# A hybrid decoder step on one core: another order of eight weight places, and sample tokens turned whole

## The diff under test

Two things are changed. In the MoE stage the eight places are filled in the order 6, 2, 3, 4, 5, 0, 1, 7 and no longer 2, 3, 0, 1, 4, 5, 6, 7. And the 64 sample tokens of V, K, x and B are turned as one block of 64 rows by whole transposes, 19 turns per layer in the place of 22 and three late ones, and copied to a stage on partitions 0 to 63; from there small transfers, one for each sequence, move its eight rows to their partitions. GpSimd issues those of V and K behind the stores of the cumulated decays, those of x and B behind the scan's broadcasts of steps 3 and 5 and after the last projection; ScalarE issues those of the last x in step 7. The tiles that are moved into are cleared once at the start.

```diff
-    return (2, 3, 0, 1)[(q - Q_OUT) % 4] if q < Q_MOE else (2, 3, 0, 1, 4, 5, 6, 7)[(q - Q_MOE) % WIDER]
+    return (2, 3, 0, 1)[(q - Q_OUT) % 4] if q < Q_MOE else (6, 2, 3, 4, 5, 0, 1, 7)[(q - Q_MOE) % WIDER]
...
+        v_stage = states_out[0:NS, 0, 0:D]
+        x_stage = states_out[0:NS, 0, D:2 * D]
+        k_stage = states_out[0:NS, 1, 1536:1536 + RH * DK]
+        b_stage = states_out[0:NS, 1, 1536:1536 + G * N]
...
-            return L * 11 + i // 2 + 1
+            return L * (TURNS // 2 + (i % 2 == 0)) + i // 2 + 1
...
-                if t < 2:
-                    return pe.transpose(out, src[:, cols(t)], ident)
-                for j in range(4):
-                    own = TILE0[t] + j * DS
-                    mm = pe.matmul(out[32 * j:32 * j + DS, :], src[:, own:own + DS], ident, start=True, stop=True,
-                                   skip_group_check=True)
-                return mm
+                return pe.transpose(out[0:TOKN[t], :], src[:, tok(t)], ident)
...
-                for t in range(4):
+                for t in range(3):
...
-                def turn_late(i):
-
-                    if i < 2:
-                        for k in range(4):
-                            mm = turned_rows(psum[:, 2 + i, k * P:(k + 1) * P], xbc[:, 4 * i + k, :], 3)
-                    else:
-                        for g in range(G):
-                            mm = turned_rows(psum[:, 1, g * N:(g + 1) * N], xbc[:, 8 + g, :], 3)
-                    mm.then_inc(s_late, 1)
...
-                        if step == KD - 1:
-                            turn_late(0)
-                            turn_late(1)
...
-                            turn_late(2)
...
+                        pe.wait_ge(s_moved_vk, 256 * (L + 1))
...
+                        pe.wait_ge(s_moved_b, 128 * (L + 1))
...
-                    if nt < 12 or nt % 2 == 0:
-                        act.wait_ge(s_t, L * 22 + nt + 1)
-                        act.activation(dst, psum[:, 4 + nt % 4, 0:width], ACT.Copy).then_inc(s_tout[nt % 2], 1)
+                    if nt < 9 or nt % 2 == 0:
+                        act.wait_ge(s_t, L * TURNS + nt + 1)
+                        act.activation(dst, psum[0:n, 4 + nt % 4, 0:width], ACT.Copy).then_inc(s_tout[nt % 2], 1)
...
-                        turned(v_of[t][:, half * BANK:(half + 1) * BANK], BANK)
+                        turned((v_of[t] if t < 2 else v_stage)[:, half * BANK:(half + 1) * BANK], BANK, TOKN[t])
...
-                            late(0)
-                            late(1)
+                            for i in (13, 14):
+                                act.wait_ge(s_tout[i % 2], turned_by(L, i))
+                            for j in range(4):
+                                own = (4 + j) * DS
+                                act.dma_start(x_last[32 * j:32 * j + DS, :], x_stage[own:own + DS, :])\
+                                    .then_inc(s_moved_last, 16)
...
+                        act.wait_ge(s_moved_vk, 256 * (L + 1))
...
+                        act.wait_ge(s_moved_x, 64 * (L + 1))
+                        act.wait_ge(s_moved_last, 64 * (L + 1))
...
+                for i, dst in ((9, x_of[0][:, 0:BANK]), (11, x_of[1][:, 0:BANK]), (13, x_stage[:, 0:BANK]),
+                               (15, b_of[0]), (17, b_stage)):
+                    n, width = dst.shape
+                    if i == 17:
+                        dve.wait_ge(s_moved_vk, 256 * (L + 1))
+                    dve.wait_ge(s_t, L * TURNS + i + 1)
+                    dve.tensor_copy(dst, psum[0:n, 4 + i % 4, 0:width]).then_inc(s_tout[1], 1)
...
+                        if t == 1:
+                            dve.wait_ge(s_moved_x, 64 * (L + 1))
                         times_dt(t + 1)
...
-                        dve.wait_ge(s_lateout, L * 3 + 2)
+                        dve.wait_ge(s_moved_last, 64 * (L + 1))
                         times_dt(3)
...
+                    if t == 2:
+                        dve.wait_ge(s_moved_vk, 256 * (L + 1))
...
+            def move(dst, stage, gb, moved):
+
+                for j in range(4):
+                    own = (4 * gb + j) * DS
+                    pool.dma_start(dst[32 * j:32 * j + DS, :], stage[own:own + DS, :]).then_inc(moved, 16)
+
+            pool.memset(v_tok[:, 2, :], 0.0)
+            pool.memset(states_out[:, 1, 0:D + RH * DK], 0.0)
+            pool.memset(k_tok[:, 2, :], 0.0)
+            pool.memset(x_tok[:, 2, :], 0.0).then_inc(s_cleared, 1)
+            pool.wait_ge(s_cleared, 1)
...
+                for i in (4, 5):
+                    pool.wait_ge(s_tout[i % 2], turned_by(L, i))
+                for gb in range(GB):
+                    move(v_of[2 + gb], v_stage, gb, s_moved_vk)
+                pool.wait_ge(s_tout[0], turned_by(L, 8))
+                for gb in range(GB):
+                    move(k_of[2 + gb], k_stage, gb, s_moved_vk)
...
+                    if step == 3:
+                        for i in (13, 14):
+                            pool.wait_ge(s_tout[i % 2], turned_by(L, i))
+                        move(x_of[2], x_stage, 0, s_moved_x)
+                    if step == 5:
+                        pool.wait_ge(s_tout[1], turned_by(L, 17))
+                        move(b_of[2], b_stage, 0, s_moved_b)
+                pool.wait_ge(s_proj, (L + 1) * 45)
+                pool.wait_ge(s_moved_b, 128 * L + 64)
+                move(b_last, b_stage, 1, s_moved_b)
```

More of the change, by code:

```diff
@@ L353, in build @@
         s_wide = sem("s_wide")
-        s_late = sem("s_late")
-        s_lateout = sem("s_lateout")
+        s_cleared = sem("s_cleared")
+        s_moved_vk = sem("s_moved_vk")
+        s_moved_x = sem("s_moved_x")
+        s_moved_last = sem("s_moved_last")
+        s_moved_b = sem("s_moved_b")
         s_off = sem("s_off")
@@ L445, in build @@
         NNORM = 3
+        TURNS = 19
         gam = gammas()
@@ L723, in scores_cb @@
                     mm.then_inc(s_cb, 1)
-                for i in (20, 21):
+                for i in (TURNS - 2, TURNS - 1):
                     pe.wait_ge(s_tout[i % 2], turned_by(L, i))
@@ L795, in mixer @@
                     if i == 0 and t in (1, 2):
-                        if t == 2:
-                            pe.wait_ge(s_lateout, L * 3 + 2)
                         chunk_states(t - 1)
@@ L1395, in evac, with turned @@
                     n_evac += 1
-                def turned(dst, width):
+                def turned(dst, width, n=P):
                     nonlocal nt
-                    if nt < 12 or nt % 2 == 0:
-                        act.wait_ge(s_t, L * 22 + nt + 1)
-                        act.activation(dst, psum[:, 4 + nt % 4, 0:width], ACT.Copy).then_inc(s_tout[nt % 2], 1)
+                    if nt < 9 or nt % 2 == 0:
+                        act.wait_ge(s_t, L * TURNS + nt + 1)
+                        act.activation(dst, psum[0:n, 4 + nt % 4, 0:width], ACT.Copy).then_inc(s_tout[nt % 2], 1)
                     nt += 1
@@ L1411, in mixer @@
                     n_evac += 1
+                act.wait_ge(s_cleared, 1)
                 evac(dt_tmp[:, 5, :])
@@ L1428, in mixer @@
                     if c == 3:
-                        for t in range(4):
-                            turned(k_of[t], BANK)
+                        for t in range(3):
+                            turned(k_of[t] if t < 2 else k_stage, BANK, TOKN[t])
                     for cc in range(c * 3 // 2, (c + 1) * 3 // 2):
@@ L1443, in mixer @@
                             act.wait_ge(s_silu, (L + 1) * CC)
-                        turned(x_of[t][:, half * BANK:(half + 1) * BANK], BANK)
+                        turned((x_of[t] if t < 2 else x_stage)[:, half * BANK:(half + 1) * BANK], BANK, TOKN[t])
                 for t in range(3):
-                    turned(b_of[t], G * N)
-                act.wait_ge(s_t, L * 22 + nt + 1)
+                    turned(b_of[t] if t < 2 else b_stage, G * N, TOKN[t])
+                act.wait_ge(s_t, L * TURNS + nt + 1)
                 b = 4 + nt % 4
@@ L1454, in mixer @@
                 act.wait_ge(s_raw_free, L + 1)
[L1455 to L1460, removed]
                 for step in range(10):
@@ L1475, in mixer @@
                         if step == KD - 1:
-                            late(0)
-                            late(1)
-                    else:
-                        if step == KD:
-                            late(2)
+                            for i in (13, 14):
[4 more added lines that the diff above has]
+                                    .then_inc(s_moved_last, 16)
+                    else:
                         memory(1)
                     if step == 4:
+                        act.wait_ge(s_moved_vk, 256 * (L + 1))
                         act.wait_ge(s_cs, L * 2 + 1)
```

## The program it belongs to

```python
def trunk(x, pos0, mem_k, mem_v, conv_prev, ssm_prev, ret_prev, ...):
    for i in range(DEPTH):
        m, c_new, s_new, r_new = parallel_mixer(rmsnorm(x, norm_mix[i]), ...)
        x = x + m
        x = x + cross_attend(rmsnorm(x, norm_mem[i]), mem_k[i], mem_v[i], w_mq[i], w_mo[i])
        x = x + hier_moe(rmsnorm(x, norm_ffn[i]), ...)
...
    xbc, conv_new = causal_conv(xbc, conv_prev, conv_w, conv_b)      # in parallel_mixer
    xbc = jax.nn.silu(xbc)
    xs, Bm, Cm = jnp.split(xbc, [SSD_WIDTH, SSD_WIDTH + SSD_GROUPS * SSD_STATE], axis=-1)
...
    y_diag = jnp.einsum('bclgs,bcghls,bcsghp->bclghp', CB, Lmat, xdt)   # in ssd_scan
    chunk_states = jnp.einsum('bclgn,bclgh,bclghp->bcghpn', Bc, decay_to_end, xdt)
...
    o_intra = jnp.einsum('bchls,bcshe->bclhe', scores, v)            # in retention_chunkwise
    chunk_kv = jnp.einsum('bclhd,bclhe->bchde', k_end, v)
...
    for e in range(N_EXPERTS):                                       # in hier_moe
        a = jax.nn.silu(hf @ w_gate[e]) * (hf @ w_up[e])
        y = y + gates[:, e:e + 1] * (a @ w_down[e])
```

## Where the time went without the edit

| quantity | value |
|---|---|
| time, median of 3 runs | 1565.42 us (1564.32 to 1568.04) |
| profiled execution, its own time | 1559.88 us |
| its span, mean granted clock | 1558.1 us, 0.984 |
| PE busy | 1478.9 us (95%), 8096 instructions |
| PEld (weight load) busy | 928.4 us (60%) |
| DVE busy | 536.0 us (34%) |
| ACT busy | 264.9 us (17%) |
| POOL busy | 46.5 us (3%) |
| DMA | 396.18 MB, mean 254 GB/s |

### Profiler output for the unedited kernel

One profiled execution on the slowest core, in us unless ns is written; L12 is line 12 of the kernel. 1 busy time (PEld: TensorE's weight loads), 2 busy tenths in 40 slices (PEclk: granted clock), 3 DMA queues, 4 the chain that ended last, 5 costly groups with the idle time before them and its releaser, 6 DMA issues.

```text
span 1558.1 us, 19244 instructions
## 1 busy us (share of the span) xinstructions
PE 1478.9 (95%) x8096; PEld 928.4 (60%) x8096; DVE 536.0 (34%) x1136; ACT 264.9 (17%) x587; POOL 46.5 (3%) x78
## 2 busy tenths in 40 slices
PE   7999999899999989999999998998999999799997
PEld 5777668577766634444367776685776666344443
DVE  3323655571123412222224155536511423122212
ACT  1013322130012210101100143211300212010102
POOL 0000000000000000000000000000000000000000
PEclk9999999999999989999999999999999999899999
DMA  8224322885348599999913233328932777999993
GB/s 325 108 108 163 137 98 80 321 329 199 125 172 369 214 421 426 425 425 428 420 66 154 108 146 111 140 84 339 354 117 108 278 297 289 415 427 427 426 427 164
DMA packets 34187, 396.18 MB, mean 254 GB/s; under 512 B 4806, under 2 KB 5254, under 8 KB 9392
## 3 DMA queue, kind: packets, MB, share of 16 engines
q1 hardware_dynamic: 26192, 358.95, 57.5%
q0 software_dynamic: 7904, 35.94, 5.8%
HBM read 370.21 MB, written 27.37 MB: 255 GB/s over the span
## 4 chain that ended last, share of the span: by engine, by line
PE 87%; DMA 6%; DVE 3%; ACT 1%; DVEq 1%; issue 1%; POOL 0%; SPq 0%; ACTq 0%; POOLq 0%
PE psum L604 38%; PE psum L1209 12%; PE psum L964 9%; PE psum L1229 7%; PE psum L1254 5%; DMA h_rows<-work 2%; DMA ring<-stream 1%; DMA work<-h_rows,row_of 1%; PE psum L620 1%; PE psum L998 1%; PE psum L1043 1%; PE psum L1061 1%; PE psum L1185 1%; PE psum L1014 1%; PE psum L611 1%; DMA work<-acum_flat 1%
## 5 line engine op out<-in xcount | busy, mean ns | idle before, releaser
L604 PE MATMUL psum<-rest,ring 128*128 128x320 f32 x1664 | 456.1, 434 | 0.9 <-issue 0.9
L604 PEld LDWEIGHTS psum<-rest,ring 128*128 128x128 f32 x1664 | 313.9, 190 | 134.8 <-issue 7.5
L604 PE MATMUL psum<-store,ring 128*128 128x256 f32 x512 | 121.1, 392 | 6.8 <-DMA ring<-stream 6.8
L604 PEld LDWEIGHTS psum<-store,ring 128*128 128x128 f32 x512 | 98.1, 195 | 28.0 <-DMA ring<-stream 7.8
L964 PE MATMUL psum<-work,ring 128*128 128x320 f32 x384 | 104.9, 433 | 0.9 <-ACT work L1387 0.9
L964 PEld LDWEIGHTS psum<-work,ring 128*128 128x128 f32 x384 | 72.3, 190 | 30.9 <-ACT work L1387 1.8
L1209 PE MATMUL psum<-ring,work 128*64 128x512 f32 x384 | 86.1, 594 | 0.0
L604 PE MATMUL psum<-work,ring 128*128 128x320 f32 x256 | 71.4, 440 | 11.0 <-DVE work L1673 11.0
L1254 PE MATMUL psum<-work 128*128 128x320 f32 x256 | 76.9, 444 | 0.5 <-issue 0.5
L1679 DVE TENSOR_TENSOR x<-x,psum 128x320 f32<-128x320 f32 x32 | 15.6, 487 | 178.7 <-PE psum L964 126.6
L2153 DVE TENSOR_TENSOR x<-x,psum 128x320 f32<-128x320 f32 x128 | 59.8, 485 | 48.2 <-PE psum L1254 44.6
(11 more groups left out here) (309 smaller groups left out, 1544.4 us busy)
## 6 DMA issues: line engine op xcount, KB each, us to landing
ring<-stream SPq DMA_DIRECT2D x99, 2048.0 KB, 11.1
work<-stream SPq DMA_DIRECT2D x24, 2048.0 KB, 19.3
states_out<-stream SPq DMA_DIRECT2D x20, 2048.0 KB, 14.1
store<-stream SPq DMA_DIRECT2D x12, 2048.0 KB, 22.0
rest<-stream SPq DMA_DIRECT2D x12, 2048.0 KB, 21.9
st_out<-states_out POOLq DMA_DIRECT2D x12, 1024.0 KB, 11.2
st_out<-work POOLq DMA_DIRECT2D x6, 1024.0 KB, 8.0
work<-acum_flat POOLq DMA_DIRECT2D x10, 256.0 KB, 3.9
```

The source lines that it names most:

```text
L604: mm = pe.matmul(out, w[:, a:a + P], rhs[:, j, :], start=(j == 0), stop=(j == KD - 1))
```

## Measured

The kernel now needs 1.4% less time.

The changed kernel takes 1541.58 us (median; 1539.63 to 1545.07), the kernel before, timed beside it, 1565.24 us. The ratio is 0.9856, 95% interval 0.9832 to 0.988, which is 23.7 us less. The profiled execution of the changed kernel took 1539.63 us itself, with a span of 1537.5 us, 20.6 us under the span of before.

The account below looks back on a forecast made before the run. TensorE, busy for 95% of the span, was taken as the bound, so only its work and waits count. 1565.4 less 11 for the turns and 13 for the order of places gave 1541 us, range 1532 to 1551.

Parts of the forecast that it names:

- The gain of the order: MoE stage, new order of the eight places: 12 us of TensorE's wait for the first gather plus 1 us of clock.
- The reading of the rows behind it: Start of the MoE stage before: the third load waited for a place, so four were issued together at 529 to 534 us.
- The mechanism: MoE stage: with only two loads in flight at the token-row stores, the first gather starts some 7 to 9 us earlier.
- The clock: MoE stage: 1 us gained from the clock that fell after TensorE's wait for the first gather.
- The later loads keep the lead that they had, since TensorE sets the pace: MoE stage: loads after the first ones stay as far ahead as before; no loss was counted.
- The turns: Turning sample tokens by whole transposes: TensorE sheds about 15 us of work, of which 11 us were counted as gain.
- the gain under the projections: Turns under the projections: come off only as far as the convolution on VectorE does not hold the end of that stage.
- The late turns: 80 records, 2.4 us per layer, where TensorE runs without a gap; expected to come off whole.
- no wait was expected for the moves: Small row transfers on GpSimd and ScalarE, issued some steps ahead of their readers: no wait expected for them.

## Looking back

### Why the prediction was right, and which of its steps were wrong

The forecast was 1541 us, and 1541.58 us was measured. The main cause of the gain is the moment at which the weight loads of the MoE stage are issued. Before, five loads of 2 MB went out within 5 us as the attention output ended; the stores of the token rows, issued some 3 us behind the last of them, took 14 to 19 us to land, and TensorE waited 13.1 us in two layers for a gather that needs those stores. With the new order of places alone the kernel took 1549.73 us beside 1563.74 us and that wait was gone; with the new order kept but the burst of five loads put back the whole change took 1558.2 us beside 1565.07 us, and the wait was 15.3 us. The Trainium skill, page "DMA: Bandwidth & Descriptors", section "Issuing engines are not separate DMA queues", says that transfers started by different engines run on the same 16 DMA engines and interleave; this case's trace agrees: the stores, issued by GpSimd, landed after 13.9 and 18.6 us (median by size, layer 0) behind SyncE's burst, and after 7.7 and 7.8 us without it.

**The gain of the order, forecast at 13 us, was right as a sum and wrong in its terms.** The reading of the rows behind it was slightly off: it was the fourth load of the stage that held the queue, not the third, and five went out together, not four. The mechanism stood: the gather was to start 7 to 9 us earlier, and counted from the issue of the stores it started 9.5 us earlier (13.5 us behind them for 23.0). The wait went wholly, 13.1 us where 12 were forecast. The clock was undersized at 1 us: behind the wait of before the granted clock was 0.74 for 12 us (0.76 for 11 us in layer 1), so that 32 matmuls took 8.66 us where they now take 7.1, and from the first expert matmul to the end of the stage the two layers gained 18.4 us, 5.3 more than the wait. Not forecast at all were 3.7 us given back at the start of layer 1, where weight loads now run while VectorE sums the squares: 2.1 us of a longer wait of TensorE, and the rest in 112 matmuls that took 31.88 us for 30.31. A further 1.1 us, in the packing of tokens in layer 1, can't be put down to the order: its 32 matmuls took 5.44 us with the burst put back and 6.64 us with the old order and the new turns. With the third weight load and the memory tokens' load of layer 1 held back, TensorE's wait at that start fell from 3.8 to 1.7 us, and those matmuls took 30.31 us again.

**"The later loads keep the lead that they had, since TensorE sets the pace" held for the change, but for a weaker reason than given.** Six loads of 2.1 MB at the 427 GB/s of the trace take 29.5 us, and TensorE needs 27.2 us for the pair of experts that uses them (the time from one pair to the next in the middle of the stage): the stage lives on its lead. When the same burst was removed by issuing the loads later, after the stores had landed, the wait for the gather went too, but 15.9 us of waits for weights came and the kernel took 1571.98 us. The change gains because the loads come earlier, at 489 us in place of 529 us.

**The turns were forecast at 11 us, of the 15 that TensorE sheds in small matmuls, and bring about 8.** Alone they took the kernel from 1563.74 to 1555.56 us. Two steps of that term missed, in opposite directions. The forecast had the convolution on VectorE hold back part of the gain under the projections. It did not: that stretch fell by 5.9 us in each layer. In the convolution VectorE had waited for ScalarE up to 1.7 us at a time; those waits are gone from the trace, which fits a ScalarE that has fewer turns to copy, and TensorE's wait for the end of the stage stayed at 1.61 us. The late turns, 2.4 us per layer, were to come off whole because TensorE ran there without a gap. Nothing of them was left: the scan up to the first retention step became 1.5 and 3.0 us longer. The next paragraph has the cause, but for 1.5 us of layer 1: there the 24 matmuls behind a wait of 2.3 us, which was as long before, ran at a granted clock of 0.76, and with the new order of places alone, without any move, they did so too (0.77).

**The step that failed outright is that no wait was expected for the moves.** It looked at when the rows land and not at what issuing them costs the engine that does it. ScalarE issues the last x's four moves in 3.22 us, 0.8 us each, and the exponentials for the end of the second chunk stand behind them in its order. VectorE therefore waits 4.54 us, TensorE 0.45 and 2.13 us behind it, and then the granted clock falls from 1.00 to 0.76 for 7 us. With those four moves issued by GpSimd, the rest unchanged, the kernel took 1534.23 us, 7.4 us less, and the scan was 2.9 and 2.4 us shorter in the two layers. In layer 0 that puts it 1.4 us under the kernel before, where the late turns were to bring 2.4: a step later TensorE then waits 1.50 us for VectorE, for 0.70 us before the change.

So the sum met the measurement in part by chance. Inside the order's term, 4.3 us of clock that was not counted and 1.1 us more of the wait stood against 3.7 us given back at the start of layer 1. The turns fell about 3 us short, which is no more than the difference between what the profiled spans lost (20.6 us) and what the medians lost (23.7 us), so that it hardly shows in the total.

### What to carry to other kernels

A queue that issues loads in a fixed order waits with all of them for its next place; put the places that come free early first, and look at what small transfer on the chain is issued right behind a burst of large ones. Removing a burst by issuing it later only helps if the stage has lead to spare. A small transfer costs its issuing engine time in program order: before putting one on an engine that computes, look at which engine waits for the instruction after it.

### What the runs showed of the hardware that was not expected

A short wait of TensorE can be followed by a stretch at a lower clock that costs nearly as much again. In the scan of the changed kernel, after 2.13 us of idle time in a stretch otherwise at 1.00, the granted clock was 0.76 over the next 7 us, a mixture of its two levels of 1.2 and 2.4 GHz, and 16 matmuls took 5.25 us for 3.72 (busy us and instructions of PE, PEld, DVE, ACT and POOL in that window, then granted clock, DMA share and GB/s):

```profile
237.00:244.00 7.00, 6.98 (x55) 6.06 (x56) 5.89 (x14) 1.35 (x4) 0.00 (x0) 0.76 0.04 11
```

It need not happen: in the execution with two loads of layer 1 held back, the same wait of 2.13 us in layer 0 was followed by 16 matmuls in 3.72 us and a granted clock of 1.00. Nor does a fall need a change at its place. In layer 1 of the changed kernel these two rows (timeline of PE) took 1.12 and 5.61 us; in the kernel before, behind a wait of 2.21 us at the same place, they took 0.66 and 4.57 us:

```profile
951.52 1.12 PE L798 MATMUL psum<-store,work 128*64 128x128 f32 x8 [2.33 <-DVEq L1881]
952.57 5.61 PE L613 MATMUL psum<-rest,ring 128*128 128x320 f32 x16
```

VectorE stood still for 2.57 us, with no other engine to wait for, while bulk loads ran, against 0.44 us with the loads ended. The Trainium skill, page "Runtime: NRT & Kernel Launch", section "Instruction fetch mechanics", says that each sequencer fetches its next page of instructions over a DMA queue of its own, mostly hidden. The numbers here would fit such a fetch held up by the loads and so not hidden, but no run shows that it was the fetch.
